# Half-precision copies of later inputs, another order of the local tiles, and fewer repeated waits in an eight-core encoder layer

## The diff under test

Four things. (1) A new step `cast` during the prompt's full attention writes bf16 copies of weight blocks 16, 0 and 1 (`wbf`) and of all sample tiles (`xbf`) to memory, 29 DMAs from memory to memory; s then loads its tiles and blocks 0 and 1 from them, the last output block is read from its copy too, and the gates on `s_om` are set anew. (2) The local tiles are taken in the order `SEQ`: the tile with the meta tokens first in p, the two own tiles 0 and 1 last in s; the copies of meta rows follow the first tile of a kvb block, and the DMAs that build VH follow the eighth. (3) At the start, TensorE waits for the identity only ahead of its first transpose, the six broadcasts of gains wait until the fourth local tile has landed, the table for the maximum of the bias is 8 x 465 in place of 120 x 31. (4) TensorE, ScalarE and VectorE leave out a wait on a value that they have waited for already; TensorE also leaves out its wait for a streamed tile, and for `v_done` ahead of a projection group.

```diff
+SEQ = {"p": [11, 4, 5, 6, 7, 8, 9, 10, 0, 1, 2, 3], "s": [2, 3, 4, 5, 6, 7, 8, 9, 0, 1]}
...
-                if G(k - 3)["kind"] == "kvb" and G(k - 3)["slot"] == nslot - 1:
+                if G(k - 3)["kind"] == "kvb" and G(k - 3)["slot"] == seq[0]:
                     out.append(("meta", G(k - 3)))
+            if G(k - 1) and G(k - 1)["kind"] == "kvb" and G(k - 1)["slot"] == seq[7]:
+                out.append(("vh", G(k - 1)))
...
         def x_pace(x):
-            return x["slot"] if x["slot"] < 6 else x["slot"] + 1
+            return 9 + 4 * x["pos"] if x["pos"] < 5 else 22 + x["pos"]
...
         def tensor_engine():
-            PE.wait_ge(s_one, 1)
-            PE.wait_ge(d_id, 16)
+            had = {}
+            def wait(sem, value):
+                if value > had.get(id(sem), 0):
+                    had[id(sem)] = value
+                    PE.wait_ge(sem, value)
...
                         if kind_of_load == "loc":
-                            POOL.wait_ge(s_om, 9 + 2 * x_pace(it))
+                            POOL.wait_ge(d_cast, 16 * 29)
+                            POOL.wait_ge(s_om, x_pace(it))
...
-                    src = (xloc if kind_of_load == "loc" else xseq)[it["tag"]][a, :, :]
+                    if si:
+                        src = xbf[a if kind_of_load == "loc" else 10 + a, :, :]
+                    else:
+                        src = (xloc if kind_of_load == "loc" else xseq)["p"][a, :, :]
...
                         if b == 0:
                             POOL.wait_ge(s_pv, NV[0])
+                            POOL.wait_ge(s_om, 12)
                         else:
-                            POOL.wait_ge(s_om, 24)
+                            POOL.wait_ge(s_om, 31)
...
-                                       in_=wl[b, :, c4 * 2048:c4 * 2048 + 2048]).then_inc(d_wq[it["buf"][1]][c4], 16)
+                                       in_=(wbf if it["si"] else wl)[b, :, c4 * 2048:c4 * 2048 + 2048]).then_inc(d_wq[it["buf"][1]][c4], 16)
...
+                elif st == "cast":
+                    POOL.wait_ge(s_sc, 1)
+                    for b in (16, 0, 1):
+                        POOL.dma_start(out=wbf[b, :, :], in_=wl[b, :, :]).then_inc(d_cast, 16)
+                    for t in range(10):
+                        POOL.dma_start(out=xbf[t, :, :], in_=xloc["s"][t, :, :]).then_inc(d_cast, 16)
+                    for t in range(16):
+                        POOL.dma_start(out=xbf[10 + t, :, :], in_=xseq["s"][t, :, :]).then_inc(d_cast, 16)
...
-            SP.dma_start(out=rpbt[0:120, 0:31], in_=rpbd[:, :]).then_inc(d_const, 16)
+            SP.dma_start(out=rpbt[0:8, :], in_=rpbd[:, :]).then_inc(d_const, 16)
+            SP.wait_ge(d_x[0][SEQ["p"][3]], 16)
             for i in range(6):
```

More of the change, by code:

```diff
@@ L99, in new_x @@
             return x
-        local = [new_x(slot=s, src=("loc", s), px=state["px"] + s, col=s % 8, bank=3) for s in range(nslot)]
+        seq = SEQ[tag]
+        local = {s: new_x(slot=s, pos=q, src=("loc", s), px=state["px"] + q, col=q % 8, bank=3) for q, s in enumerate(seq)}
         state["px"] += nslot
@@ L104, in plan @@
             b = new_block("kvb", hp)
-            for s in range(nslot):
+            for s in seq:
                 new_group(b, slot=s, x=local[s])
@@ L190, in plan @@
         order.append(("begin", {"tag": tag, "si": si, "groups": groups, "xs": xs}))
-        order.append(("xload", local[0]))
+        order.append(("xload", local[seq[0]]))
         order.append(("wfetch", blocks[0]))
[L194 to L197, removed]
+        for slot in seq[1:]:
+            order.append(("xload", local[slot]))
+        order.append(("wfetch", blocks[1]))
         if tag == "p":
-            order.append(("wfetch", blocks[1]))
             for c in range(4):
@@ L278, in plan @@
                 out.append(("sqx", x))
-            if k == 1 and si == 0:
+            if k == 6 and si == 0:
                 out.append(("consts", {}))
-            if k == 8 and si == 0:
+            if k == 12 and si == 0:
                 out.append(("consts2", {}))
@@ L287, in plan @@
             if k == nslot + 1:
-                out.append(("rsq", {"si": si, "own": own, "x": local[own + 7]}))
+                out.append(("rsq", {"si": si, "own": own, "x": local[seq[-1]]}))
             for i, bl in enumerate(blocks):
@@ L296, in plan @@
                             out.append(("wscale", (bl, c)))
-                    if k == tick_of[i][0] - 1 and i >= 2:
+                    if k == tick_of[i][0] - 1 and 2 <= i < 12:
                         out.append(("wkeep", bl))
@@ L340, in plan @@
             order.extend(out)
+        if tag == "p":
+            order.append(("wkeep", blocks[12]))
+        order.append(("wfetch", outb[2]))
+        if tag == "p":
+            for n in range(3):
+                order.append(("wkeep", outb[n]))
+            order.append(("cast", {}))
         order.append(("sc", vs[1]))
@@ L609, in build_program @@
         d_vh = sem("d_vh")
+        d_cast = sem("d_cast")
         d_res = [sem(f"d_res{i}") for i in range(5)]
@@ L806, in tensor_engine @@
                     if v - (NV[0] if si else 0) == 0:
-                        PE.wait_ge(s_be, NB[si])
-                        PE.wait_ge(s_tev, NG[si] - 3)
+                        wait(s_be, NB[si])
+                        wait(s_tev, NG[si] - 3)
                     if v - (NV[0] if si else 0) == 1:
[L810 to L814, removed]
+                        wait(s_tev, NG[si])
+                        wait(s_vs, NM[si])
+                        wait(s_bf, NB[si])
+                        wait(*kh_done(groups[NG[si] - 1]))
+                        wait(*v_done(groups[NG[si] - 1]))
                     if v - (NV[0] if si else 0) >= 2:
-                        PE.wait_ge(s_ex, v - 1)
+                        wait(s_ex, v - 1)
                     for a, t in enumerate(it["tiles"]):
@@ L824, in tensor_engine @@
                     if v == 0 or v == NV[0]:
[L825 to L828, removed]
+                        wait(*v_done(groups[NG[si] - 1]))
+                        wait(*kh_done(groups[NG[si] - 1]))
+                        wait(s_ma, si + 1)
+                    wait(s_ex, v + 1)
                     if it["first"] and it["blk"]["f"] > 0:
-                        PE.wait_ge(s_fc, 2 * it["blk"]["f"])
+                        wait(s_fc, 2 * it["blk"]["f"])
                     for a, t in enumerate(it["tiles"]):
@@ L866, in scalar_engine, with wait @@
         def scalar_engine():
+            had = {}
+            def wait(sem, value):
+                if value > had.get(id(sem), 0):
+                    had[id(sem)] = value
+                    ACTE.wait_ge(sem, value)
             for st, it in order:
@@ L889, in scalar_engine @@
                     n, z = it["n"], it["z"]
-                    ACTE.wait_ge(s_mm, n + 1)
-                    ACTE.wait_ge(*rs_ready(it))
+                    wait(s_mm, n + 1)
+                    wait(*rs_ready(it))
                     if z >= 2:
-                        ACTE.wait_ge(*v_done([g for g in groups if g.get("z") == z - 2][0]))
+                        wait(*v_done([g for g in groups if g.get("z") == z - 2][0]))
                     ACTE.activation(out=TH[z % 2][:], in_=ps[:, it["bank"], 256:512], func=ACT.Tanh,
@@ L897, in scalar_engine @@
                     n, r = it["n"], it["r"]
-                    ACTE.wait_ge(s_pow, n + 1)
-                    ACTE.wait_ge(*v_done(it))
+                    wait(s_pow, n + 1)
+                    wait(*v_done(it))
                     if r >= 2:
-                        ACTE.wait_ge(s_t2, r - 1)
+                        wait(s_t2, r - 1)
                     if it["si"]:
-                        ACTE.wait_ge(s_t1, NT1[1])
+                        wait(s_t1, NT1[1])
                         for y in range(3):
-                            ACTE.wait_ge(d_y[y], 16 * len([q for q in range(32) if q % 3 == y]))
+                            wait(d_y[y], 16 * len([q for q in range(32) if q % 3 == y]))
                     for h in range(2):
@@ L929, in scalar_engine @@
                         if it["j"] == 0 and pair_before(it):
-                            ACTE.wait_ge(s_bs, pair_before(it))
+                            wait(s_bs, pair_before(it))
                         dst = QT[:, :, it["j"] * 128:(it["j"] + 1) * 128]
@@ L935, in scalar_engine @@
                         if it["t"] == 0:
-                            ACTE.wait_ge(s_ma, si + 1)
+                            wait(s_ma, si + 1)
                         kt, c = key_tile(tag, it["t"])
@@ L965, in scalar_engine @@
                     q = it["q"]
-                    ACTE.wait_ge(s_ot, q + 1)
+                    wait(s_ot, q + 1)
                     ACTE.copy(out=OTT[:, 0:8, it["j"] * 128:(it["j"] + 1) * 128],
@@ L989, in vector_engine @@
                 elif st == "consts2":
[L990 to L992 removed]
+                    wait(d_rm2, 16)
```

(31 more changed lines are left out.)

240 lines of the change are left out of this document (122 added, 118 removed).

## The program it belongs to

```python
u = rms_norm(h, norm_w) @ w_in                       # 2048 -> 6656
qa, ka, va, za, qb, kb, vb, zb = split(u)
qa, ka = rope(rms_norm(qa)), rope(rms_norm(ka))
ya = global_gqa(qa, ka, va) * silu(za)               # 8 query heads on 2 key/value heads
yb = neighbourhood_attention(rms_norm(qb), rms_norm(kb), vb, rpb) * silu(zb)
return h + concat([ya, yb]) @ w_out
```

## The kernel as it stood

| what | before |
|---|---|
| timed runs, us | 2276.22, 2455.98, 2478.31 |
| profiled execution: time / span of its slowest core, us | 2282.84 / 2281.8 |
| spans of the eight cores, us | 2252.0 to 2281.8 |
| TensorE (PE) busy, ScalarE (ACT) busy | 2094.8 us (92%), 1324.6 us (58%) |
| VectorE (DVE) busy, GpSimd (POOL) busy | 805.4 us (35%), 578.0 us (25%) |
| granted TensorE clock, share of full, mean of the core | 0.974 |
| queue of GpSimd (f32 read, bf16 written) | 108.05 MB, 29.9% of 16 engines' span |
| queue of the hardware-described DMAs | 112.34 MB, 16.0% |

### One profiled run, no edit

One profiled execution on the slowest core, in us unless ns is written; L12 is line 12 of the kernel. 1 busy time (PEld: TensorE's weight loads), 2 busy tenths in 40 slices (PEclk: granted clock), 3 DMA queues, 4 the chain that ended last, 5 costly groups with the idle time before them and its releaser, 6 DMA issues.

```text
span 2281.8 us, 49823 instructions; the slowest of 8 cores (2252.0 to 2281.8 us)
## 1 busy us (share of the span) xinstructions
PE 2094.8 (92%) x15354; PEld 1149.6 (50%) x15354; DVE 805.4 (35%) x2368; ACT 1324.6 (58%) x2518; POOL 578.0 (25%) x913
## 2 busy tenths in 40 slices
PE   4899998988999989999999996879999999989999
PEld 2344444444444456666666652334444545456644
DVE  3464645456555510000000020244343535522221
ACT  3452524356777769999999930034353536769800
POOL 3352333325776620000000000022323323610000
PEclk9899999999999999999999997989999999999999
DMA  9947475779888672000000049942313154430064
GB/s 123 161 107 139 87 149 109 135 154 176 154 156 152 117 143 87 2 1 2 2 2 2 2 113 188 188 100 81 96 56 108 44 133 109 91 117 1 25 175 134
DMA packets 64812, 223.58 MB, mean 98 GB/s; under 512 B 7982, under 2 KB 20142, under 8 KB 59950
## 3 DMA queue, kind: packets, MB, share of 16 engines
q0 software_dynamic: 26496, 108.05, 29.9%
q1 hardware_dynamic: 38062, 112.34, 16.0%
HBM read 277.50 MB, written 48.23 MB: 143 GB/s over the span
## 4 chain that ended last, share of the span: by engine, by line
PE 44%; ACT 24%; issue 11%; DMA 11%; DVE 4%; POOL 4%; DVEq 0%; ACTq 0%; another core or an unknown queue 0%; POOLq 0%; SPq 0%
PE ps L748 32%; ACT PT L962 23%; PE ps L861 6%; DMA y<-ysb 4%; DMA xTp<-xloc_p 2%; POOL ST L1258 2%; PE ps L800 1%; DMA VH<-VM 1%; PE ps L764 1%; PE ps L785 1%; DMA xTp<-xseq_p 1%; DMA RK<-ropek 1%; POOL T L1282 1%; DVE ps L1127 1%; DMA WXp<-wl 1%
## 5 line engine op out<-in xcount | busy, mean ns | idle before, releaser
L748 PE MATMUL ps<-W,xTp 128*128 128x512 bf16 x2832 | 654.1, 386 | 47.7 <-DMA ident<-identd 26.1
L962 ACT ACTIVATE PT<-ps,negc 128x1536 bf16<-128x1536 f32 x448 | 632.0, 1548 | 14.8 <-PE ps L819 11.7
L886 ACT ACTIVATE JK<-ps 128x128 bf16<-128x128 f32 x594 | 158.6, 273 | 525.3 <-PE ps L748 522.7
L748 PEld LDWEIGHTS ps<-W,xTp 128*128 128x128 bf16 x2832 | 270.7, 99 | 364.6 <-issue 80.0
L748 PE MATMUL ps<-W,xTs 128*128 128x512 bf16 x1920 | 434.0, 380 | 18.8 <-DVE ysb L1173 15.0
L1258 POOL TENSOR_TENSOR ST<-ST,mhalf 128x2 f32<-128x2 f32 x297 | 210.9, 710 | 510.0 <-DVE ST L1034 501.7
L834 PEld LDWEIGHTS ps<-VAEp,PT 128*128 128x128 bf16 x4096 | 259.9, 97 | 90.0 <-issue 10.5
L748 PEld LDWEIGHTS ps<-W,xTs 128*128 128x128 bf16 x1920 | 181.8, 98 | 225.2 <-issue 27.1
L834 PE MATMUL ps<-VAEp,PT 128*128 128x129 bf16 x4096 | 290.1, 220 | 2.7 <-DVE OC L1149 0.7
L819 PE MATMUL ps<-QAp,KATp 128*128 128x512 bf16 x1024 | 278.7, 379 | 4.3 <-ACT PT L962 2.4
L1149 DVE COPY OC<-ps 128x258 f32<-128x258 f32 x64 | 24.4, 421 | 564.6 <-PE ps L834 564.6
(11 more groups left out here) (115 smaller groups left out, 2182.9 us busy)
## 6 DMA issues: line engine op xcount, KB each, us to landing
xTp<-xseq_p POOLq DMA_DIRECT2D x65, 512.0 KB, 6.8
W<-wl POOLq DMA_DIRECT2D x60, 512.0 KB, 16.3
wbf<-W SPq DMA_DIRECT2D x12, 2048.0 KB, 8.9
W<-wbf SPq DMA_DIRECT2D x12, 2048.0 KB, 8.9
ores<-xres SPq DMA_DIRECT2D x64, 256.0 KB, 4.7
y<-ysb SPq DMA_DIRECT2D x64, 256.0 KB, 3.8
RK<-ropek SPq DMA_DIRECT2D x81, 128.0 KB, 3.3
xTs<-xseq_s POOLq DMA_DIRECT2D x16, 512.0 KB, 6.4
```

Source lines behind the costliest of these rows:

```text
L748: m = PE.matmul(ps[:, it["bank"], :], lhsT=XT[it["tag"]][:, it["slot"], c, :], rhs=w[:, c, :], start=(c == 0), stop=(c == 15))
L886: ACTE.activation(out=JK[n % 2 * 2 + h][:], in_=ps[:, it["bank"], h * 128:(h + 1) * 128], func=ACT.Square, accum_out=ST[n % 4][:, h:h + 1] ...
L962: ACTE.activation(out=PT[v % 3][:, 0:n], in_=ps[:, b:b + 3, :].rearrange("p a n -> p (a n)")[:, 0:n], func=ACT.Exp, bias=negc[:, 0:1]).the ...
```

## On the chip

The edit saved 4.3% of the run time.

The changed kernel takes 2182.9 us (median; the undisturbed runs lie between 2179.2 and 2183.3). Against the kernel before, measured beside it, the ratio is 0.957 [0.954, 0.961]: 4.3% faster, some 93 to 97 us. In some runs of either kernel one die ran at a lower clock and the time was some per cent longer; those are left out of the ratio and of all that follows.

The account below looks back on a forecast made before the run. TensorE, busy 92% of the span, was taken as the bound, with gains only where it idles. Output projection 42 (clock included), VH 13, start 3, waits 2: 60 us, from 2276 to 2216; 2218 with copies' loss, range 2192 to 2256.

Parts of the forecast that it names:

- The output projection: Prompt's output projection: bf16 loads shrink the 11 MB from about 70 to about 36 us; 42 us back, clock included.
- The clock: Prompt's output projection: TensorE's clock, granted at 0.69 and 0.64 around idle time, no longer falls; about 6 us of the 42.
- The repeated waits: Whole kernel: leaving out waits is worth little where matmuls are back to back; 2 us.
- VH and the order of the tiles: Prompt's projections and windowed attention: building VH earlier takes away most of its 17.5 us wait; 13 us, part being covered by another wait.
- The start: Kernel start: the identity holds TensorE 26.1 us but hardly counts, as the last local tile lands only at 55.7; 3 us.
- The copies in full attention: Prompt's full attention: DMA queues nearly empty there, so copies lose only a little, moving the forecast from 2216 to 2218 us.
- its way to the other side: Full attention: 29 copies compete with it or finish late, eating the gain, ending at 2300 us; slower by over 2%: 0.05.
- The other half of the risk: Sample's start: copies finish late and hold gated loads, so it waits for its last tiles and block 1; end 2300 us.

## Afterwards

### Why the forecast was right in direction and too small

**The main cause of the measured 4.3%.** Two parts, of nearly one size, carry it: TensorE, ScalarE and VectorE no longer issue some 3800 waits on values that they had already seen, and the output projection of the prompt no longer shares the DMA engines with f32 loads. With only the repeated waits put back, the changed kernel went from 2182.9 to 2225.6 us (+43); with the bf16 copies undone, the output projection alone went from 123 back to 161 to 169 us (+38 to 46). The new order of the local tiles, with VH (the meta tokens' values for the windowed attention) built earlier, adds 14 to 20 us, the start about 4, and the copies themselves take some 24 us away in full attention. The sum, 43 + 41 + 17 + 4 - 24 with middle values, is 81 us, of 87.5 us by which the mean of the eight spans fell. The measured 93 to 97 us are of the slowest core, and there 10 to 12 us more can be named: in cores 4 and 5 before, the prompt's four qzb blocks (queries and gates of the windowed heads, each right after the block that VH is built from) took 168 to 169 us, in the six others 155 to 158. TensorE's wait for VH was longer in them, 17.5 us in core 4 and 17.3 in core 5; in core 3 it was (who waits for whom: us in total, times, longest)

```profile
PE ps L800 <- DMA VH<-VM: 9.6, 5, 2.6
```

After the change all eight cores take 135 us. Why VH came later to those two isn't shown. The forecast fell 35 to 39 us short: 41 by the waits and, the other way, 22 by the copies, then 4 by VH, 1 by the start and these 10 to 12.

**The output projection: right.** The forecast said that TensorE stood there behind a chain that ended at full DMA engines, and that halving the bytes of the sample's tiles and three weight blocks would give back 42 us. Measured, 42 us in the mean of eight cores, and 38 to 46 with that part alone undone. Of the 42.6 us of waits for the result's buffer 1.2 are left. The clock came back with the idle time: 1.00 in all windows read after, where it had been granted at 0.64 and 0.69 around the pauses before.

**The repeated waits: the step that failed.** The forecast said "the waits left out are worth little where matmuls are back to back; 2 us". They were worth 43 (the run that put them back has 398 waits of TensorE more than the kernel before had; its projections of the sample were 0.9 us longer than there). The premise was false: in the windowed attention and the streaming stage matmuls are in short groups of 2, 4 and 1 between projection groups of 16, and a wait is an instruction of its own ahead of each. At one busy place TensorE's short pieces take 0.96 us without the repeated waits and 1.85 us with them; summed over all 119 stretches between the sample's projection groups it is 97.4 and 119.8 us, and the groups themselves take the same 388 us. The profile before showed it, but not among the waits with a name: the gaps are 0.1 to 0.4 us, nearly all counted as busy or not shown. A hint stood in the view of the projection's line, which puts down to "issue" (us, times), before, after, and after with the waits back:

```profile
  issue: 114.3, 230
...
  issue: 31.9, 31
...
  issue: 69.5, 193
```

Not all of it is the waits, as the third row shows. The forecast looked at the list of TensorE's waits, where the same line had 7 us. Also, 17 of the 43 us come from the waits of ScalarE and VectorE, though neither engine was over 58% busy; that they count because they lie in the loop from a projection's end through squares, scales and transposes back to TensorE is argued, not shown. The sample's projections show the cause pure: 506 us before, 484.0 after, 506.5 again with all waits back, 501.1 with TensorE's alone, and 484.0 with the old order of the tiles.

The Trainium skill says in "Perfetto Trace Analysis", section "Identifying Dependency Chains", that an instruction that waits on several engines may have extra event-semaphore instructions put before it. The traces agree: event-semaphore instructions of TensorE are 4075 before, 1807 in the changed kernel and 4473 with its waits back, with the same 15354 matmuls.

**VH and the order of the tiles: right in kind, too small.** 13 us were forecast of the 17.5 us that the profile put down to VH's DMAs in core 4. With the old order and its own list of slots the four qzb blocks took 154.7 us against 135.1 in one core, and the span of the same core was 14 us longer. In core 4, the slowest before, the blocks went from 167.9 to 135.2 us, of which 6 belong to the repeated waits (141.4 with those put back). The times of whole runs are too scattered to say more than 18 to 49 us.

**The start: small, as forecast, but for another reason.** The forecast gave 3 us, as the last local tile sets the end of the first block. The first matmul does start at 14.2 us instead of 26.1. But the gains, broadcast by DMAs that now come after the fourth tile, land at 66.6 us behind f32 loads, and TensorE stands 16.1 us behind VectorE for them. One wait was taken away and another put there; the first block ends 3.5 us earlier in the mean of eight cores. That this is the forecast's number is luck, as what holds the block is another thing. The start was never put back alone, so these 3.5 us can hold a part of the other changes, and what the kernel takes with the gains asked for first wasn't tried.

**The copies in full attention: seen as a risk, priced at 2 us, cost 24.** This is the second term that was mis-sized. The forecast named competition with attention as its way to the other side, and left 2 us for it. Attention went from 516.4 to 540.1 us in the mean of eight cores (531 to 546); with the copies undone it took 516 us again, and with the same copies spread over the stage 526. It isn't bandwidth for operands: keys, values and queries lie on chip. It is TensorE's instructions, which come by a DMA queue of their own through the same DMA engines. While the copies fill the engines, TensorE stops for up to 5.6 us in the middle of work that has no wait in it; all 32 such stops of over 2 us in the eight cores ended 0.9 to 1.5 us after the next block of 16384 bytes of that queue had ended, and before the change there were none (13 with the copies spread). In the 4.47 us stop the block took 1.2 us on the way but started 2.1 us after TensorE had stopped. Why it starts late isn't shown; that spreading the same copies takes away more than half of the loss says that it is more the piling up than the bytes. The other half of the risk, late loads that hold the sample's start, didn't come: TensorE's wait there is 1.2 us.

The Trainium skill, in "Runtime: NRT & Kernel Launch", section "Instruction fetch mechanics", tells that a sequencer fetches its instructions by a DMA queue of its own in blocks of 16 KiB, and calls the cost mostly hidden. The trace agrees with the blocks: 15 packets with 0.25 MB on that queue between 800 and 1000 us. It agrees with "mostly hidden" where no copies run, and doesn't in this stretch, where TensorE of one core has some 20 us of idle time of this kind (15.4 and 4.2 us in two lines) and the slower exponentials behind it.

### What to carry to other kernels

Where an engine's work is cut into many short groups, count its wait instructions as work: waits whose value has been seen already cost nothing to leave out, and their price lies in gaps of 0.1 to 0.4 us that no list of waits names; compare how long a whole step takes, not the idle time. A transfer moved to a stage with idle DMA engines is free only if it doesn't fill them, since instructions come the same way: spread it, as the same 29 copies cost 10 us spread and 24 in a burst. And when one transfer is put later to let another through, look at who waits for it first.

### What the runs showed of the hardware

- A DMA burst slowed a stage whose operands were all on chip: in three windows with the share at 0.98 to 1.02 ScalarE did 30 or 31 exponentials in 50 us (35 in a fourth), with it at 0.06 it did 36. TensorE stopped for 4.47 us inside a group of matmuls, until 1.2 us after a block of 16384 bytes of its instruction queue had landed; the same holds, with 0.9 to 1.5 us, for all 32 stops of over 2 us.
- 1558 waits of ScalarE and VectorE, engines that were 58% and 35% busy over the span before, were worth 17 us; 2666 of TensorE, 26 us.
- In the output projection, with the sample's inputs read as bf16, the nearly full DMA engines moved 221 to 312 GB/s (share 0.93 to 0.98); with f32 read and bf16 written among it, 181 to 193 (share 0.99, and 0.81 for 182).
